# A streaming-encoder trunk on one core: the PEER gate grid stored by token chunk, its tiles asked for by ScalarE, and four rows of the first adaLN formed later by VectorE and GpSimd

**Profile.** One profiled execution on the slowest core, in us unless ns is written; L12 is line 12 of the kernel. 1 busy time (PEld: TensorE's weight loads), 2 busy tenths in 40 slices (PEclk: granted clock), 3 DMA queues, 4 the chain that ended last, 5 costly groups with the idle time before them and its releaser, 6 DMA issues. The chain is left out here.

```text
span 3922.8 us, 42416 instructions
## 1 busy us (share of the span) xinstructions
PE 3212.6 (82%) x14355; PEld 2101.7 (54%) x14355; DVE 2545.4 (65%) x4818; ACT 659.1 (17%) x1706; POOL 1146.7 (29%) x893
## 2 busy tenths in 40 slices
PE   8899777986588887888877977788488888988885
PEld 3343673876355555555533455577355555555552
DVE  0186762796678767867872055487586677678676
ACT  0103000144111111111111132124211111111111
POOL 0001000093334343434430000047243333433342
PEclk9899898998789999999988998899789999999997
DMA  7316012069999999999992101218999999999996
GB/s 272 125 39 238 27 45 106 4 97 120 379 383 379 372 410 377 374 408 374 381 386 102 64 2 43 109 22 130 203 381 413 368 381 372 414 374 376 399 370 262
DMA packets 497996, 988.85 MB, mean 252 GB/s; under 512 B 281756, under 2 KB 316246, under 8 KB 432014
## 3 DMA queue, kind: packets, MB, share of 16 engines
q1 hardware_dynamic: 424046, 449.57, 35.9%
q0 software_dynamic: 73760, 536.91, 33.3%
HBM read 950.72 MB, written 35.68 MB: 251 GB/s over the span
## 5 line engine op out<-in xcount | busy, mean ns | idle before, releaser
L1933 POOL DMA_INDIRECT pages<-in_uv,pages x512 | 828.3, 1618 | 1330.1 <-DVEq L1963 1197.2
L2211 PE MATMUL banks<-h_chan,u_ring 128*128 128x256 f32 x4096 | 991.8, 398 | 195.2 <-DMA u_ring<-in_uT 145.9
L2211 PEld LDWEIGHTS banks<-h_chan,u_ring 128*128 128x128 f32 x4096 | 816.0, 201 | 431.3 <-DMA u_ring<-in_uT 193.9
L1961 DVE SCALAR_TENSOR_TENSOR gain_row<-pages,gain_row 128x1024 f32<-128x1024 f32 x508 | 652.6, 1285 | 269.9 <-ACTq L2100 223.5
L1972 DVE CUSTOM_DVE_ANT_0 pages<-pages,h_tok 128x1024 f32<-128x1024 f32 x512 | 609.1, 1221 | 83.2 <-DMA pages<-in_uv,pages 82.9
L2239 PE MATMUL banks<-mod_rows,h_tok 128*128 128x512 f32 x1024 | 497.0, 632 | 170.3 <-DVE h_tok L2027 170.3
L2239 PE MATMUL banks<-mod_rows,h_chan 128*128 128x512 f32 x1024 | 477.0, 611 | 32.3 <-DVE h_chan L2027 19.8
L2239 PEld LDWEIGHTS banks<-mod_rows,h_tok 128*128 128x128 f32 x1024 | 206.9, 205 | 394.2 <-issue 389.1
L1921 POOL TENSOR_SCALAR mod_rows<-c_rows,mod_rows 128x128 f32<-128x128 f32 x320 | 285.0, 908 | 287.4 <-ACTq L2080 213.1
L2239 PEld LDWEIGHTS banks<-mod_rows,h_chan 128*128 128x128 f32 x1024 | 200.1, 197 | 243.1 <-issue 221.6
L273 PE MATMUL banks<-pages,h_chan 128*128 128x512 f32 x640 | 280.2, 601 | 13.1 <-DVEq L239 11.2
(11 more groups left out here) (276 smaller groups left out, 2653.4 us busy)
## 6 DMA issues: line engine op xcount, KB each, us to landing
u_ring<-in_uT SPq DMA_DIRECT2D x256, 512.0 KB, 14.8
mod_rows<-in_uv SPq DMA_DIRECT2D x256, 512.0 KB, 17.6
pages<-in_ada_w SPq DMA_DIRECT2D x24, 2048.0 KB, 8.1
gate_grid<-pages SPq DMA_DIRECT2D x16, 2048.0 KB, 13.8
pages<-in_peer_w_q SPq DMA_DIRECT2D x8, 2048.0 KB, 14.8
mod_rows<-gate_grid SPq DMA_DIRECT2D x32, 512.0 KB, 22.3
cond<-gate_grid SPq DMA_DIRECT2D x32, 512.0 KB, 18.2
pages<-in_diff_w_qkv SPq DMA_DIRECT2D x6, 2048.0 KB, 8.0
```

What stands on the lines that cost most here:

```text
L1933: pool.indirect_dma_start(uv[s], None, uv_tab, bass.IndirectOffsetOnAxis(ap=experts[:, slot:slot + 1], axis=0))\
L1961: dve.scalar_tensor_tensor(acc[:, :], v_row, weight[:, slot:slot + 1], acc[:, :], ALU.mult, ALU.add)
L2211: last = pe.matmul(core.psum[:, 4 + i % G_RING, 0:DT], u_tiles[:, i % U_RING, d, :], core.hT[:, d, SPLIT:S], start=(d == 0), stop=(d == KD ...
```

**Timings so far.**

| | before |
|---|---|
| time, median of 3 | 3913.49 us (3911.65 to 3916.99) |
| the profiled execution: time / span | 3924.61 us / 3922.8 us |
| granted TensorE clock, mean | 0.909 of full speed |
| TensorE busy (matmul) | 3212.6 us, 82% |
| VectorE busy | 2545.4 us, 65% |
| ScalarE busy | 659.1 us, 17% |
| GpSimd busy | 1146.7 us, 29% |
| DMA packets | 497996, of them 281756 under 512 B |
| moved by DMA | 988.85 MB, mean 252 GB/s |

**Reference program.**

```python
D_MODEL = 1024; SEQ = 512; DEPTH = 2
PEER_HEADS = 8; PEER_KEYS = 128; PEER_EXPERTS = 128 * 128; PEER_TOPK = 16

def modulate(x, g, shift, scale):
    return rms_norm(x, g) * (1 + scale[:, None, :]) + shift[:, None, :]

def peer(h, w_q, subkeys, u_tab, v_tab):
    def block(hb):
        ...
        gate = jax.nn.softmax(top_s.astype(jnp.float32), axis=-1).astype(hb.dtype)
        act = jax.nn.gelu(jnp.einsum('thkd,td->thk', u_tab[e], hb), approximate=False) * gate
        return jnp.einsum('thk,thkd->td', act, v_tab[e])

def reference(...):
    cond = jax.nn.silu(c)
    for l in range(DEPTH):
        mod = cond @ ada_w[l] + ada_b[l]
        sh1, sc1, g1, sh2, sc2, g2 = jnp.split(mod, 6, axis=-1)
        h = modulate(x, norm_mix_g[l], sh1, sc1)
        if l % 2 == 0:
            z = h @ hyb_w_in[e]
            ya = conformer_conv(z[..., :2 * CONV_WIDTH], ...)
            yb = rwkv7_time_mix(z[..., 2 * CONV_WIDTH:], ...)
            y = jnp.concatenate([ya, yb], axis=-1) @ hyb_w_out[e]
        else:
            y = diff_attention(h, positions, diff_w_qkv[o], ...) @ diff_w_out[o]
        x = x + g1[:, None, :] * y
        h = modulate(x, norm_ffn_g[l], sh2, sc2)
        x = x + g2[:, None, :] * peer(h, peer_w_q[l], peer_subkeys[l], peer_u[l], peer_v[l])
    return rms_norm(x, final_g)
```

**Modification.** Three things:

- The gate grid in HBM was one row of 256 tokens for each expert. It becomes one block for each chunk of 32 tokens, laid out as (second key, first key, token in the chunk), so that each partition stores 16 KB in one run. A read of four expert tiles then picks 512 bytes for each partition and chunk.
- The first two groups of gate tiles are asked for by SyncE, the later ones by ScalarE. VectorE reads the gates with a stride.
- The first stage forms only the first two adaLN rows (shift and scale of the first norm). The other four are formed under the input projection: GpSimd asks for 16 pieces of 256 columns of the weights (1 MB each); VectorE multiplies and adds eight of them, in 64 operations, into per-partition partial sums, and GpSimd the other eight, with products and a tree of sums. Partition 0 of the partial sums starts from the bias, the others from zero. While the mixer's output is normalised, eight matmuls by a matrix of ones sum them over the partitions and ScalarE copies them back.

```diff
@@ -54,6 +54,8 @@
 LN_EPS = 1e-5
 GN_EPS = 64e-5
 FAR = -1e30
+EARLY_COLS = 2 * D
+PIECE = 256
 
 
 class Core:
@@ -73,6 +75,7 @@
         self.ident = self.sb("ident", [P, P])
         self.small = self.sb("small", [P, 64])
         self.cond = self.sb("cond", [P, KD, P])
+        self.cond_column = self.small[:, 48:48 + KD]
         self.rows = self.sb("c_rows", [P, 1, P])
         self.psum = stack.enter_context(nc.psum_tensor("banks", [P, 8, COLS], F32))
 
@@ -120,14 +123,18 @@
 
     nc, A = core.nc, core.A
     c_loaded, ident_steps = core.sem("c_loaded"), core.sem("ident_steps")
-    core.bias_loaded = core.sem("bias_loaded")
+    core.bias_loaded, core.bias_first = core.sem("bias_loaded"), core.sem("bias_first")
+    zeroed = core.sem("partials_zeroed")
     with nc.Block() as block:
         @block.sync
         def _(sp):
             sp.dma_start(core.rows[0:KD, 0, :], A["c"].rearrange("a (k p) -> (a k) p", p=P)).then_inc(c_loaded, 16)
             stream.start(sp)
-            sp.dma_start(core.mod[:, :, :].rearrange("p a b -> p (a b)"), row(A["ada_b"][0]))\
+            sp.dma_start(core.mod[:, 0:2, :].rearrange("p a b -> p (a b)"), row(A["ada_b"][0][0:EARLY_COLS]))\
               .then_inc(core.bias_loaded, 16)
+            sp.wait_ge(zeroed, 1)
+            sp.dma_start(core.mod[0:1, 2:6, :].rearrange("p a b -> p (a b)"), A["ada_b"][0][EARLY_COLS:].unsqueeze(0))\
+              .then_inc(core.bias_first, 16)
             sp.wait_ge(c_loaded, 16)
 
         @block.gpsimd
@@ -138,6 +145,8 @@
             pool.affine_select(out=core.ident[:, :], in_=core.ident[:, :], compare_op=ALU.not_equal, fill=1.0,
                                base=0, pattern=[[-1, P]], channel_multiplier=1).then_inc(ident_steps, 1)
             pool.wait_ge(ident_steps, 2)
+            pool.memset(core.mod[:, 2:6, :], 0.0)
+            pool.drain().then_inc(zeroed, 1)
 
 
 class Columns:
@@ -304,7 +313,7 @@
 
 
     silu_done, turned = core.sem("c_silu_done"), core.sem("c_turned")
-    column = core.small[:, 0:KD]
+    column = core.cond_column
     with core.nc.Block() as block:
         @block.tensor
         def _(pe):
@@ -455,7 +464,7 @@
     return Columns(core, "even", cols, rows, [parts, [(0, taps)]]), par, tap
 
 
-def even_in(core, stream, par, tap):
+def even_in(core, stream, par, tap, piece_room):
 
 
 
@@ -464,6 +473,13 @@
     value, gate, acc = core.tiles(Z_VALUE), core.tiles(Z_GATE), core.tiles(CONV_ACC)
     u = core.page(10, 2)[:, 0:TILES * (S + PAD + 2)].rearrange("p (a b) -> p a b", a=TILES)
     sig, padded = core.sem("conv_sig"), core.sem("conv_padded")
+    ada_w = core.A["ada_w"][0][:, EARLY_COLS:].rearrange("(k p) n -> p k n", p=P)
+    pieces = core.h[:, :, :].rearrange("p a (b n) -> p (a b) n", n=PIECE).rearrange("p (s k) n -> p s k n", s=2)
+    partial = core.mod[:, 2:6, :].rearrange("p a b -> p (a b)")
+    piece_loaded, piece_used = [core.sem(f"piece_loaded{s}") for s in range(3)], core.sem("piece_used")
+    PIECES = 4 * D // PIECE
+
+    own_piece = piece_room[:, :].rearrange("p (k n) -> p k n", k=KD)
 
     def evacuate(act, c, s, width):
         for j in range((width + P - 1) // P):
@@ -479,9 +495,45 @@
         @block.gpsimd
         def _(pool):
             pool.memset(u[:, :, 0:PAD], 0.0).then_inc(padded, 1)
+            def load_piece(n):
+
+                slot = 2 if n >= PIECES // 2 else n % 2
+                buffer = own_piece if slot == 2 else pieces[:, slot, :, :]
+                pool.dma_start(buffer, ada_w[:, :, n * PIECE:(n + 1) * PIECE]).then_inc(piece_loaded[slot], 16)
+
+            load_piece(0)
+            load_piece(1)
+            load_piece(PIECES // 2)
+            pool.wait_ge(core.bias_first, 16)
+            for n in range(PIECES // 2):
+                if n + 2 < PIECES // 2:
+                    pool.wait_ge(piece_used, n + 1)
+                    load_piece(n + 2)
+                pool.wait_ge(piece_loaded[2], 16 * (n + 1))
+                pool.tensor_tensor(own_piece, own_piece, over(core.cond_column, [P, KD, PIECE], 2), ALU.mult)
+                pool.drain()
+                for half in (KD // 2, KD // 4, KD // 8):
+                    pool.tensor_tensor(own_piece[:, 0:half, :], own_piece[:, 0:half, :], own_piece[:, half:2 * half, :],
+                                       ALU.add)
+                    pool.drain()
+                m = PIECES // 2 + n
+                part = partial[:, m * PIECE:(m + 1) * PIECE]
+                pool.tensor_tensor(part, part, own_piece[:, 0, :], ALU.add)
+                pool.drain()
+                if m + 1 < PIECES:
+                    load_piece(m + 1)
 
         @block.vector
         def _(dve):
+            dve.wait_ge(core.bias_first, 16)
+            for n in range(PIECES // 2):
+                dve.wait_ge(piece_loaded[n % 2], 16 * (n // 2 + 1))
+                part = partial[:, n * PIECE:(n + 1) * PIECE]
+                for k in range(KD):
+                    dve.scalar_tensor_tensor(part, pieces[:, n % 2, k, :], core.cond_column[:, k:k + 1], part,
+                                             ALU.mult, ALU.add)
+                    last = dve.drain()
+                last.then_inc(piece_used, 1)
             dve.wait_ge(sig, 1)
             dve.wait_ge(padded, 1)
             dve.tensor_tensor(u[:, :, PAD:PAD + S], value, gate, ALU.mult)
@@ -1095,10 +1147,19 @@
     stat = core.page(M_RB)[:, 0:2 * PAIRS].rearrange("p (m n) -> p m n", m=2)
     yT = core.tiles(M_RK)
     g, bonus = core.tiles(Y_G), core.tiles(Y_BONUS)
-    var_ready, root, normed, turned = (core.sem("o_" + n) for n in ("var_ready", "root", "normed", "turned"))
+    var_ready, root, normed, turned, ones_set, summed, sum_read = (
+        core.sem("o_" + n) for n in ("var_ready", "root", "normed", "turned", "ones_set", "summed", "sum_read"))
+    ones = core.page(T_V)[:, 0:P]
+    partial = core.mod[:, 2:6, :].rearrange("p a (b n) -> p (a b) n", n=COLS)
+    sums = 4 * D // COLS
 
     with nc.Block() as block:
         block.sync(stream.start)
+
+        @block.gpsimd
+        def _(pool):
+            pool.memset(ones, 1.0)
+            pool.drain().then_inc(ones_set, 1)
 
         @block.vector
         def _(dve):
@@ -1132,9 +1193,17 @@
         def _(act):
             act.wait_ge(var_ready, 1)
             act.activation(stat[:, 1, :], stat[:, 1, :], ACT.Sqrt).then_inc(root, 1)
+            for n in range(sums):
+                act.wait_ge(summed, n + 1)
+                act.copy(partial[:, n, :], core.psum[:, 4 + n % 4, :]).then_inc(sum_read, 1)
 
         @block.tensor
         def _(pe):
+            pe.wait_ge(ones_set, 1)
+            for n in range(sums):
+                if n >= 4:
+                    pe.wait_ge(sum_read, n - 3)
+                pe.matmul(core.psum[:, 4 + n % 4, :], ones, partial[:, n, :], start=True, stop=True).then_inc(summed, 1)
             pe.wait_ge(normed, 1)
             for t in range(TILES):
                 for c in range(NC):
@@ -1149,7 +1218,8 @@
 
     w_out = Stream(core, "w_out0", core.A["hyb_w_out"][0])
     columns.finish()
-    even_in(core, w_in, par, tap)
+    with core.nc.sbuf_tensor("own_piece", [P, KD * PIECE], F32) as piece_room:
+        even_in(core, w_in, par, tap, piece_room)
     f = Factors(core, own)
     conv_and_decays(core, par, f, core.later)
     rwkv_factors(core, par, f)
@@ -1777,8 +1847,7 @@
     hot_second = core.mod[:, 2:4, :].rearrange("p a (n k) -> p (a n) k", k=KEYS)
     by_slot = core.mod[:, V_RING, 0:3 * DT].rearrange("p (m t) -> p m t", m=3)
     stage = [core.page(2 * n, 2).rearrange("p (i t) -> p i t", t=CHUNK) for n in range(2)]
-    gate_tiles = [core.mod[:, V_RING, :].rearrange("p (n t) -> p n t", n=GATE_GROUP),
-                  core.cond[:, :, :].rearrange("p a b -> p (a b)").rearrange("p (n t) -> p n t", n=GATE_GROUP)]
+    gate_tiles = [core.mod[:, V_RING, :], core.cond[:, :, :].rearrange("p a b -> p (a b)")]
     w_first = core.half_h(1).rearrange("p (n t) -> p n t", t=DT)
     gate2 = core.mod[:, 5, :]
     gate2_halves = gate2.rearrange("p (a b) -> p a b", a=2)
@@ -1811,6 +1880,12 @@
     BLOCK_BUILDS = P // BUILD
     CHUNK_GROUPS = BLOCK_BUILDS // QUARTERS
 
+    def load_gates(engine, group):
+
+        engine.dma_start(gate_tiles[group % 2].rearrange("p (c n) -> p c n", c=DT // CHUNK),
+                         grid[:, :, group * GATE_GROUP:(group + 1) * GATE_GROUP, :].rearrange("c p i t -> p c (i t)"))\
+              .then_inc(gate_loaded[group % 2], 16)
+
     def filler(g):
 
 
@@ -1864,8 +1939,7 @@
             def store_gates(n):
 
                 sp.wait_ge(built_read, (n + 1) * CHUNK_BUILDS)
-                sp.dma_start(grid.rearrange("(n p) t -> p n t", p=P)[:, :, n * CHUNK:(n + 1) * CHUNK],
-                             stage[n % 2]).then_inc(stored[n % 2], 16)
+                sp.dma_start(grid[n], stage[n % 2]).then_inc(stored[n % 2], 16)
 
             for i in range(U_RING):
                 load_u(i)
@@ -1886,14 +1960,9 @@
```

(21 more changed lines are left out.)

**Estimate beforehand.** TensorE was taken to set the first adaLN's time, and transfers to bound the gate building's end and the dense loop. 3913 - 37 (adaLN) - 70 (gates) = 3806 us; predicted 3805 us, 3755 to 3865.

**After the run.** Run time went down by 1.1%.

| | before | after |
|---|---|---|
| time, median | 3915.24 us (3911.65 to 3921.48, 4 runs) | 3872.8 us (3869.21 to 3875.78, 4 runs) |
| ratio | | 0.989, 95% interval 0.9872 to 0.9907 |
| span of the profiled execution | 3922.8 us | 3871.8 us |
| DMA packets, of them under 512 B | 497996, 281756 | 266704, 19741 |

What follows compares the result with a forecast made beforehand.

Steps and rivals of the forecast that it cites:

- the gain expected from longer stores: End of PEER's gate building: stores in 16 KB runs end soon after the last build, about 37 us each layer, 75 in all.
- The shorter first stage, 61 us: First adaLN, set by TensorE: eight of twelve column blocks go, taking 61 us off a path that nothing else covers.
- The pace of VectorE's pieces: Input projection: GpSimd turns of 18 us delay VectorE's last piece to about 100 us; convolution ends 36 us later, 24 lost.
- The fear that full-width GpSimd operations run more than twice as slow as the narrow one: Input projection, part of the strongest opposite case: projection grows by over 110 us; kernel about 3935 us; slower 0.05.
- VectorE's own operations and the convolution beside GpSimd: Input projection: VectorE's 64 operations take 27 us, fitting its 64.1 us idle time; the convolution takes about 91 us.
- The eight summing matmuls lie beside idle engines: After the adaLN sums: the eight matmuls that sum over partitions were given no cost.
- The end of the gate building is bound by the transfers: PEER: DMA engines 94% busy at only 145 GB/s, TensorE mostly idle, since 2 MB go out in 128-byte runs, 16 times.
- The 37 us for each layer: PEER's gate building: gain from 16 KB stores and builds no longer waiting for a staging buffer, 75 us in all.
- That ScalarE asks for them changes nothing: PEER's dense loop: moving the gate-read requests to ScalarE was given no effect on time.
- The forecast of 5 us of loss for shorter reads: PEER's dense loop, bound by DMA: gate reads shrink from 1 KB to 512 bytes, 5 us taken off the 75 us gain.

**Why the prediction was wrong.**

Forecast was 107 to 110 us faster; the kernel became 42 us faster (ratio 0.989). The main cause: the gain expected from longer stores was put where nothing waited for the stores. The forecast had 75 us from the end of the gate building and the passage to PEER's dense loop, less 5 for shorter reads; of the 75, 5 came there. The whole gate part, run alone, gave 34 us, and longer stores by themselves 16 to 19. The second cause: GpSimd's work beside VectorE. In the pair of traces it took back 51 of the 68 us by which the input projection started earlier, where 24 of 61 had been forecast; the adaLN part, run alone, gave 9 us (5 to 12) where 37 had been forecast.

- **The shorter first stage, 61 us: right.** Its matmuls went from 91.4 to 30.3 us, and the projection behind it starts 68 us earlier (62 to 68 over six traces with the old first stage).
- **The pace of VectorE's pieces (the blocks of 1 MB of weights that it works through): right in kind, its size in part by luck.** GpSimd asks for them in its own loop; one turn was forecast at 18 us and takes 16, and the last piece is worked off 110 us after the projection's start (forecast: about 100). The 14 us of arithmetic in a turn are 9, though; the 4 us of waiting for weights came out at 4.3, and the rest are two requests of 0.9 us each and short gaps, which the forecast left out. The fear that full-width GpSimd operations run more than twice as slow as the narrow one didn't come true: an addition of 128x512 took 1.27 us, and the one of a single row of 512 had taken 1.72.
- **VectorE's own operations and the convolution beside GpSimd: mis-sized.** VectorE's 64 multiply-and-add operations were to take 27 us; they take 58.1. The convolution was to keep its length, a term put at nothing without a reason; it went from 82.2 to 96.6 us of busy time. Both are stalls beside GpSimd: with GpSimd's arithmetic left out, and all weights still loaded, the same operations take 31.0 and 82.2 us, and the kernel 3816 us, 57 less. A 0.75 us operation of VectorE that started together with a 3.59 us product of GpSimd took 4.08 us. When VectorE's pieces were asked for first, so that the convolution started as early as before the change, the convolution took 125.2 us and only 12 us of the kernel's time came back. So the projection takes 214 us instead of 163: the convolution starts 47 us later, takes 14 us more from start to end, and had 10 us of slack. The forecast had it end 36 us later against 12 us of slack; it is 61 against 10. The Trainium skill, "SBUF — State Buffer", section "SBUF: two separate sides", says that a VectorE operation with two SBUF inputs and a GpSimd operation that reads SBUF exclude each other on one pair of ports, and that whichever starts first keeps it for the whole instruction. The trace agrees: 4.08 us for the operation that met the 3.59 us product.
- **A hole in TensorE's work costs again afterwards.** TensorE idles 53 us at the end of the projection; the granted clock is 0.79 of full speed from 200 to 250 us and 0.59 from 250 to 300 us, mixtures of its levels of 2.4 and 1.2 GHz, where it was 1.00 from 200 to 300 us before the change. The eight matmuls right behind the hole take 6.5 us together; without the hole, before the change, they took 3.7.
- **"The eight summing matmuls lie beside idle engines": nearly.** The last four of them wait 6.8 us for ScalarE's copies, and the transposes behind them start only when they are done. VectorE waits 7.4 to 7.9 us for these transposes in the four traces with the sums, and 5.3 to 6.8 us in the six without: 1 to 2 us.
- **"The end of the gate building is bound by the transfers": this step failed, and it cost the most.** It read a DMA share of 0.94 and an idle TensorE in the same 50 us as cause and effect. Half of that window in layer 0 lies behind the last building matmul (975.0 us), and in layer 1 the whole of it does (2797.8 us); the window there also moved 333 GB/s and not 145. The 37 us for each layer stand on no row; TensorE's idle time in the two windows was 35.7 and 31.8 us. With the stores in 16 KB runs the DMA share during the building of layer 0 fell from 0.80 to 0.28, and TensorE's busy time in it stayed (152 and 153 us); the building took 189.8 and 190.4 us, and the passage to the dense loop 41 us instead of 44. The end of the passage is set by a chain on VectorE: 17 us of choosing experts, then the first gathers (VectorE waits 17.7 us for them before, 15.3 after), between them dot products, then the first gated tile. The profile before had shown it: while the gates were built, ScalarE's copies into the staging buffers waited 62 us for TensorE's matmuls and not at all for a store.
- **What longer stores do give:** with them alone (same requesting engine, reads of 1 KB from the same memory, which then hold the gates of other tokens) the kernel took 3900 us in place of 3916, and 3882 in place of 3901 with ScalarE asking, each difference uncertain by 7 to 10 us. Building and passage together are 2 to 5 us shorter in each layer. The dense loops were 7 and 4 us shorter with SyncE asking, and 11 and 5 with ScalarE, but unchanged loops scatter by up to 8 us from trace to trace, so where the rest of the gain lies isn't shown. In the passage of layer 0 the DMA engines moved 346 GB/s in place of 277, and in the loop behind it their share is 0.95 before and 0.96 after; that the loop starts with more of its first transfers done is argued from this and was not tried by itself.
- **"That ScalarE asks for them changes nothing": wrong.** With the old layout it makes the kernel 15 to 20 us faster, and without it the new layout is a loss: read by SyncE, the kernel took 3971 us, 55 more than before. That is the 512-byte reads alone: back at 1 KB, with all else the same, it took 3900 us. VectorE's wait for gate tiles was 138 us before, 275 with 512-byte reads asked for by SyncE, 150 with 1 KB reads. When ScalarE asks, short and long reads give 3882 us both. The forecast of 5 us of loss for shorter reads thus priced the bytes, and not what a late read holds up. Two things change with the engine that asks, and no run parts them: the queue, where the gate reads no longer stand among the weights, and the moment, as ScalarE asked some 10 us earlier on average. The second seems to matter: reads of 512 bytes took longer to land when ScalarE asked (34.3 and 30.0 us, against 11.4 and 28.1), and yet VectorE waited 117 us for them in place of 275. The Trainium skill, "DMA: Bandwidth & Descriptors", section "Queues, rings and completion order", says that each DMA engine takes turns between the queues that have work, packet by packet. In ScalarE's queue the landing times are in line with it, as they follow the number of runs and not the bytes (34.3 and 30.0 us in 512-byte runs, 20.0 and 18.9 in 1 KB runs); in SyncE's they don't plainly (11.4 and 28.1 us against 21.7 and 18.3), and that this is the mechanism of the 71 us is not shown.

Stated shortly: 9 us come from the adaLN part and 34 from the gate part, of which 16 to 19 are the long stores and 15 to 18 that ScalarE asks.

**What to carry to other kernels.**

A stretch with busy DMA engines and an idle TensorE isn't shown to be bound by DMA until an engine is seen waiting for a transfer in it; look for the wait, see whether the transfer waited for is the one that you change, and follow the chain across the passage. When a read gets more and shorter runs, ask how long before its use it is asked for and which requests stand in line with it: the same shorter reads cost 71 us when SyncE asked for them among the weights, and nothing when ScalarE asked, earlier and in a queue of their own. Work given to GpSimd isn't free beside a VectorE that is about to be critical: price VectorE's operations with a good part of GpSimd's length added. When all meetings fell into the convolution, it lost 43 us beside 60 us of GpSimd's arithmetic, and a single operation of 0.75 us grew by 3.3 us when it met a product of 3.59 us.

**What the runs showed of the hardware that was not expected.**

- Reads of 512 KB landed in 34.3 and 30.0 us with runs of 512 bytes and in 20.0 and 18.9 us with runs of 1 KB, both in ScalarE's queue beside gathers and weight loads and behind the same long stores. In SyncE's queue, with the same stores, they landed in 11.4 and 28.1 us and in 21.7 and 18.3 us.
- A kernel can be equally fast with its waits in quite different places: with ScalarE asking, VectorE waited 270 us for gathers and 117 for gate tiles with 512-byte reads, and 383 us for gathers and none for gate tiles with 1 KB reads; 3882 us both.
- GpSimd's product of 128x2048 with a broadcast column took 3.6 us, 1.8 ns for each of the 2048 columns, where its addition of one row of 512 had taken 3.4 ns for each.
